# Hybrid mixer: the last two decays in a row and followed by the silu of z, the group sums between the two blocks of pair 16

**Trace summary.** The page is one execution under the profiler, slowest core; times in us unless marked ns, Lnnn a source line. Parts: engine busy times, 40 slices in busy tenths (PEclk is TensorE's granted clock), DMA queues, the critical chain, the costliest instruction groups (busy, mean ns, idle before and its releaser), DMA issues.

```text
span 1043.1 us, 18313 instructions
## 1 busy us (share of the span) xinstructions
PE 1033.4 (99%) x6526; PEld 931.3 (89%) x6526; DVE 798.7 (77%) x1226; ACT 618.4 (59%) x979; POOL 51.0 (5%) x70
## 2 busy tenths in 40 slices
PE   9999999999999999999999999999999999999997
PEld 7888888999999988888888888888998998888886
DVE  6888777789868888887766888776689578887763
ACT  7655555478878775565435566544467766556541
POOL 0200002100000000000111000011100000000021
PEclk9999999999999999999999999999999999999999
DMA  8866766559545666666865666676565456667671
GB/s 252 222 196 188 223 183 192 159 142 276 153 111 158 173 197 191 192 190 191 221 173 160 187 196 196 196 204 174 162 172 168 122 157 200 190 191 205 184 205 41
DMA packets 363299, 190.13 MB, mean 182 GB/s; under 512 B 6080, under 2 KB 360672, under 8 KB 363248
## 3 DMA queue, kind: packets, MB, share of 16 engines
q1 hardware_dynamic: 362848, 188.79, 64.1%
q0 software_dynamic: 256, 0.59, 0.3%
q10 hardware_dynamic: 144, 0.10, 0.1%
HBM read 187.86 MB, written 1.07 MB: 181 GB/s over the span
## 4 chain that ended last, share of the span: by engine, by line
PE 93%; DVE 3%; ACT 2%; issue 1%; SPq 1%; DMA 1%; DVEq 0%; ACTq 0%
PE psum L269 44%; PE psum L278 23%; PE psum L239 6%; PE psum L243 6%; PE psum L240 6%; PE psum L1834 1%; PE psum L254 1%; PE psum L1839 1%; PE psum L257 1%; PE psum L1763 1%; ACT whi L223 1%; DMA raw<-in_ffn_gate 1%; SPq L193 0%; DVE wlo L228 0%; PE psum L1123 0%
## 5 line engine op out<-in xcount | busy, mean ns | idle before, releaser
L228 DVE TENSOR_TENSOR wlo<-raw,whi 128x1024 fp32r<-128x1024 f32 (+1 forms) x322 | 415.3, 1307 | 68.9 <-ACT whi L223 67.4
L223 ACT ACTIVATE whi<-raw 128x1024 fp32r<-128x1024 f32 (+1 forms) x322 | 352.2, 1112 | 23.9 <-PE psum L243 19.3
L269 PE MATMUL psum<-xn,whi 128*128 128x512 f32 x1328 | 317.4, 391 | 0.0
L269 PEld LDWEIGHTS psum<-xn,whi 128*128 128x128 f32 x1328 | 244.3, 188 | 47.4
L278 PEld LDWEIGHTS psum<-xn,wlo 128*128 128x128 f32 x1328 | 170.3, 191 | 6.5
L278 PE MATMUL psum<-xn,wlo 128*128 128x256 f32 x1328 | 172.3, 283 | 0.0
L269 PE MATMUL psum<-hid,whi 128*128 128x512 f32 x704 | 166.5, 390 | 0.0
L269 PEld LDWEIGHTS psum<-hid,whi 128*128 128x128 f32 x704 | 129.9, 188 | 25.7
L239 PE MATMUL psum<-xn,whi 128*128 128x256 f32 x416 | 104.4, 289 | 0.0
L240 PE MATMUL psum<-xn,whi 128*128 128x256 f32 x416 | 101.9, 283 | 0.0
L636 ACT ACTIVATE arena<-arena 128x256 f32<-128x256 f32 x88 | 36.8, 418 | 107.2 <-DVE arena L713 107.2
(11 more groups left out here) (251 smaller groups left out, 979.6 us busy)
## 6 DMA issues: line engine op xcount, KB each, us to landing
raw<-in_ffn_down SPq DMA_DIRECT2D x64, 704.0 KB, 4.6
raw<-in_ffn_gate SPq DMA_DIRECT2D x87, 512.0 KB, 3.9
raw<-in_ffn_up SPq DMA_DIRECT2D x87, 512.0 KB, 4.0
raw<-in_hyb_w_in SPq DMA_DIRECT2D x36, 512.0 KB, 4.8
raw<-in_dif_w_qkv SPq DMA_DIRECT2D x24, 512.0 KB, 4.3
raw<-in_hyb_w_out SPq DMA_DIRECT2D x16, 512.0 KB, 4.8
raw<-in_dif_w_o SPq DMA_DIRECT2D x8, 512.0 KB, 3.9
hid<-cs_rows SPq DMA_DIRECT2D x4, 512.0 KB, 6.9
```

Source lines behind the costliest of these rows:

```text
L223: act.activation(whi[:, s, 0:k * P], raw[:, s, 0:k * P], ACT.Copy).then_inc(s_whi, 1)
L228: dve.tensor_tensor(wlo[:, s, 0:k * P], raw[:, s, 0:k * P], whi[:, s, 0:k * P].bitcast(F32), ALU.subtract).then_inc(s_wlo, 1)
L269: mm = pe.matmul(acc, tile_of(whi, s, k)[:, j, :], x[:, k0 + j, :, :], start=opens and j == 0, stop=closes and rest is not None and j == k ...
```

**Old kernel.**

| | before |
|---|---|
| time, median of 3 (lowest to highest) | 1044.61 us (1044.14 to 1045.49) |
| the profiled execution's own time | 1044.93 us |
| its span | 1043.1 us |
| TensorE matmuls busy | 1033.4 us (99%) |
| VectorE busy | 798.7 us (77%) |
| ScalarE busy | 618.4 us (59%) |
| chain that ended last | PE 93%, DVE 3%, ACT 2% |

**Computes.**

```python
def ssd_mixer(z, xbc, dt_raw, conv_w, conv_b, dt_bias, a_log, d_skip, norm_w):
    ...
    y = ssd_chunked(xa, dt, a, bm, cm)      # decay = exp(masked differences of cumulative sums), per head
    y = y + d_skip[:, None] * xa
    y = y.reshape(bsz, l, SSD_WIDTH)
    yg = (y * jax.nn.silu(z)).reshape(bsz, l, 2, 512)
    yg = rms_norm(yg, norm_w.reshape(2, 512))           # each of the two groups by itself
    return yg.reshape(bsz, l, SSD_WIDTH)

def rglru_mixer(gate, xb, ...):
    xb = causal_dwconv(xb, conv_w, conv_b)
    r_t = jax.nn.sigmoid(blocks(xb, w_ra) + b_ra)
    i_t = jax.nn.sigmoid(blocks(xb, w_ix) + b_ix)
    log_a = -8.0 * r_t * jax.nn.softplus(-lam)
    a_t = jnp.exp(log_a)
    u = jnp.sqrt(-jnp.expm1(2.0 * log_a)) * (i_t * xb)
    h = scan(h = a_t * h + u)
    return jax.nn.gelu(gate) * h

# layer 0: h += 0.5 * ffn;  h += hybrid;  h += 0.5 * ffn      layer 1: the same with attention for the hybrid
z, xbc, dt_raw, gate_b, x_b = jnp.split(rms_norm(h) @ hyb_w_in, HYB_SPLITS, axis=-1)
h = h + jnp.concatenate([ssd_mixer(...), rglru_mixer(...)], axis=-1) @ hyb_w_out
```

**Patch.**

`decay(6)` and `decay(7)` both move to step 14 of ScalarE, directly followed by the two `silu_z`; the second four `gates` go from step 14 to step 15, behind its split. On VectorE the last two `decay_products` move to step 15, `lru_ix(1)` to step 16, `gate_y` of the first three pairs of tiles from step 16 to 15, and `take_y(6)`, `take_y(7)` and `gate_y(3)` from step 17 to 16. On TensorE the group sums move from behind pair 16 to between its two blocks.

```diff
@@ -1147,7 +1147,7 @@
                 after[9 + 2 * k] += [lambda hd=hd: head_y(hd) for hd in range(4 * k, 4 * k + 4)]
             for k, s in enumerate((9, 10, 12, 13)):
                 after[s] += [lambda k=k: lru_gates(2 * k), lambda k=k: lru_gates(2 * k + 1)]
-            after[16] += [group_sums]
+            middle[16] += [group_sums]
             for j in range(18):
                 read_out(pe, p0 + j - 2)
                 for m in range(2):
@@ -1320,14 +1320,15 @@
                 todo[max(j + 3, 4)] += [lambda j=j: conv_silu(j)]
             todo[6] += [take_sums]
             todo[6] += [factors]
-            for m in range(8):
+            for m in range(6):
                 todo[8 + m] += [lambda m=m: decay(m)]
             todo[12] += [lambda t=t: gates(t) for t in range(4)]
             todo[13] += [lambda t=t: decay_of_lru(t) for t in range(4)] + [lambda t=t: tanh_of_lru(t) for t in range(4)]
-            todo[14] += [lambda t=t: gates(t) for t in range(4, 8)]
-            todo[15] += [lambda: convert_hi_half(16, 0), lambda: silu_z(0), lambda: silu_z(1), lambda: convert_hi_half(16, 1)]
+            todo[14] += [lambda: decay(6), lambda: decay(7), lambda: silu_z(0), lambda: silu_z(1)]
+            todo[15] += [lambda t=t: gates(t) for t in range(4, 8)]
+            todo[15] += [lambda: convert_hi_half(16, 0), lambda: convert_hi_half(16, 1)]
             todo[16] += [lambda: square_y(0), lambda: square_y(1), lambda: square_y(2)]
-            todo[16] += [lambda: convert_hi_half(17, 0), lambda: square_y(3), lambda: convert_hi_half(17, 1)]
+            todo[16] += [lambda: square_y(3), lambda: convert_hi_half(17, 0), lambda: convert_hi_half(17, 1)]
             todo[17] += [lambda: group_rms(0), lambda: group_rms(1)] + [lambda t=t: y_hi(t) for t in range(4)]
             todo[17] += [lambda: convert_hi_half(18, 0), lambda: convert_hi_half(18, 1), lambda: mult_of_lru(0)]
             todo[18] += [lambda t=t: y_hi(t) for t in range(4, NL)]
@@ -1555,18 +1556,18 @@
                 todo[j + 2] += [lambda j=j: conv_taps(j)]
             todo[2] += [scaled_dt]
             todo[3] += [softplus_u]
-            for m in range(8):
+            for m in range(6):
                 first_work[9 + m] += [lambda m=m: decay_products(m)]
-            for m in range(8):
+            for m in range(6):
                 first_work[11 + m - m % 2] += [lambda m=m: take_y(m)]
             first_work[12] += [lambda: take_x(2)]
             first_work[14] += [lambda: take_x(3)]
             todo[13] += [lambda: lru_ix(0)]
             todo[14] += [lambda: lru_mult2(0)]
-            todo[15] += [lambda: lru_ix(1)]
-            first_work[16] += [lambda: convert_lo_half(16, 0)] + [lambda k=k: gate_y(k) for k in range(3)]
-            first_work[16] += [lambda: convert_lo_half(16, 1)]
-            first_work[17] += [lambda: gate_y(3)]
+            first_work[15] += [lambda: decay_products(6), lambda: decay_products(7)]
+            todo[15] += [lambda k=k: gate_y(k) for k in range(3)]
+            first_work[16] += [lambda: lru_ix(1), lambda: convert_lo_half(16, 0), lambda: convert_lo_half(16, 1)]
+            first_work[16] += [lambda: take_y(6), lambda: take_y(7), lambda: gate_y(3)]
             first_work[18] += [lambda: y_rrms(0), lambda: y_norm(0)]
             for t in range(1, 4):
                 first_work[18] += [lambda t=t: y_norm(t), lambda t=t: y_lo(t - 1)]
```

**Estimate beforehand.** TensorE was taken to bound the stretch, first really waiting at the first output blocks for VectorE's last remainders of y. The delay passed on whole: 1044.6 + 1.5 = 1046.1 us, 1044.2 to 1047.3 in 8 of 10 cases.

**Effect.** The kernel needs nearly the same time, 0.21% more.

| | before | after |
|---|---|---|
| time, median (lowest to highest), 19 runs each | 1044.47 us (1043.74 to 1045.49) | 1046.76 us (1045.71 to 1047.49) |
| ratio to the kernel before, 95% interval | 1 | 1.0021 (1.0015 to 1.0027) |
| the profiled execution's own time | 1044.93 us | 1046.76 us |
| its span | 1043.1 us | 1045.0 us |

A forecast was written before the change was run, and what follows sets the result against it.

The forecast's parts named there:

- The main cause: VectorE, step 18: the read of pair 16 waits for the pair's later end and delays group 0's reciprocal, 1.3 to 1.6 us.
- Same work on TensorE: TensorE: moving the group sums between pair 16's blocks leaves the same matmuls, so its work stays.
- The sums, forecast about 3 us sooner: TensorE, pair 16: both group sums, placed between its two blocks, come about 3 us sooner.
- The same 11.15 us from the reciprocal's transpose to the last remainder: VectorE, transpose at 316.35 to last remainder of y at 327.50: same work in the same order.
- the delay passed on whole: First output blocks: TensorE already waited for y's last remainder, so the whole delay adds to the time, 1044.6 + 1.5 us.
- The delay of the read: VectorE, pair 16: read not before about 317.0, transpose at about 317.7 to 317.9, 1.3 to 1.6 us later.
- some tenths: ScalarE: longer work ahead of pair 15's rounding may cost some tenths of a us more, with no later spare waiting.
- The saved table load: ScalarE: one table load fewer, but what counts is when VectorE has made y's last remainders, not the number of loads.
- The strongest other side: Output blocks: if pair 16's read doesn't hold normalisation, at most about 1.6 us won, 1043.0 us; over 0.2% faster given 0.07.

**Why the prediction was right, and which term was too small.**

The change was forecast at 1046.1 us (1044.2 to 1047.3), 1.5 us slower, by one mechanism: the group sums between the blocks of pair 16 delay the end of that pair, VectorE's read of the pair then holds the normalisation of y, and TensorE already waits for y at the first output blocks. It took 1046.76 us, 2.3 us more than the 1044.47 us of the kernel before, ratio 1.0021. The most likely of the three outcomes was given as within 0.2%, and the measured ratio, with its interval of 1.0015 to 1.0027, lies at the edge of that and just above it: the outcome that came had been given 0.25.

**The main cause is shown.** In the changed kernel VectorE idles 2.64 us for the end of pair 16 (317.58) before it can read it, while both roots that the next work needs were done at 315.68. Four further kernels isolate it:

| sums between the blocks of pair 16 | other reordering | read of pair 16 ahead of the reciprocal | time, us | TensorE's waits in the trace, us |
|---|---|---|---|---|
| no (before) | no | yes | 1044.4 | 1.63 |
| yes (after) | yes | yes | 1046.8 | 3.16 + 0.21 |
| no | yes | yes | 1044.4 | 1.36 + 0.21 |
| yes | no | yes | 1046.3 | 3.18 + 0.39 |
| yes | yes | no | 1043.3 | 0.28 + 0.21 |
| no | yes | no | 1044.5 | 1.36 + 0.21 |

The first number in the last column is the wait at the output blocks. The second is the wait ahead of pair 15, or, in the fourth row, that of the sums for a square. Both are worked out from the starts of the matmuls. The sums in the middle cost about 2 us with the read in its old place, and gain 1.2 us with the read behind the normalisation.

The Trainium skill says of this, in "Perfetto Trace Analysis", section "Tensor Engine Instruction (MATMUL, LD_WEIGHTS)", that VectorE and ScalarE are strictly first in, first out. By that rule a ready reciprocal can't pass a waiting read, and the trace agrees: the transpose started at 318.22, behind the read, with its own operand ready at 315.68.

**Same work on TensorE: held.** 6526 matmuls before and after. The sums, forecast about 3 us sooner, ran 2.55 us sooner (from 311.10 in place of 313.65).

**The same 11.15 us from the reciprocal's transpose to the last remainder, and the delay passed on whole: held.** It took 11.14 us. Later stretches gave nothing back: TensorE resumed 1.86 us later, and the span grew by 1.9 us.

**The delay of the read: too small, and this is the step that was mis-sized.** Its start was put at no earlier than 317.0 and the transpose at 317.7 to 317.9. They came at 317.62 and 318.22, so the transpose was 1.87 us later than before, where 1.3 to 1.6 us had been forecast. The estimate took the time at which the next matmul had started before (316.92) as the end of the pair. Four things are missing in that:

- A matmul's row ends after its successor's has begun. Pair 16's last remainder ends at 317.58, and the next matmul starts at 317.42; the read begins 0.04 us behind the end: 0.20 us in all.
- The matmuls of the second block run slower at first behind the sums. Its remainders start 316.46 - 311.10 = 5.36 us behind the sums' start, not 3.27 + 1.92 = 5.19 us: 0.17 us. (Behind pair 16 the sums cost the same, but there it fell on pair 17.)
- TensorE waits 0.21 us for the rounding of pair 15. This had been left in the range as "some tenths".
- The trace of the kernel after ran 0.12 us late already at 299.6, before the first difference told on TensorE. That is a difference between two executions and not the change's.

Together this is 0.70 us: 316.92 + 0.70 = 317.62.

**The saved table load bought nothing by itself.** Of the two decays only the last changed its step; the other stood in step 14 before. ScalarE's second decay, load and `silu` now stand ahead of pair 15's rounding, which starts at 299.53 in place of 299.11 while TensorE wants the rounded block at about 300.6. With the sums put back and all else of the change kept, the kernel took 1044.43 us, as before. The 0.21 us lost at pair 15 is balanced by 0.27 us less waiting at the output blocks.

The Trainium skill prices a switch of tables, in "ScalarE: Activation LUTs", section "What ACT_TABLE_LOAD costs", at about 1.28 us for the load and 1.38 us for a drain, 2.66 us in all. The trace of the changed kernel bears out the load alone: the last exponential ended at 296.31 and `silu` began at 297.62, as ScalarE's timeline shows.

```profile
295.68 0.63 ACT L1245 ACTIVATE arena<-arena 128x512 f32<-128x512 f32 x1
296.33 1.28 ACT L1284 ACT_TABLE_LOAD   x1
297.62 2.01 ACT L1284 ACTIVATE arena<-arena 128x1024 f32<-128x1024 f32 x2
```

The whole switch took 1.31 us.

**The strongest other side was sized well.** It said that, if the read did not hold the normalisation, at most about 1.6 us could be won, for 1043.0 us. TensorE's wait was 1.63 us, and with the read moved away the changed kernel took 1043.30 us. The waits in its trace fall from 1.63 to 0.49 us, by 1.14 us, and the time by 1.1 us.

**The other half microsecond: a clock that fell in some executions, seen in one trace.** The medians of before and after differ by 2.29 us, and the waits at these places explain 1.74 us. The rest does not lie in the two profiled executions: TensorE's granted clock stayed at full speed through these waits in both, and they differ by 1.83 us. It shows between the executions of the changed kernel. Nine of its 19 had a mean granted clock of 0.998 and a median of 1046.21 us, 1.74 us above the kernel before; the other ten had 0.995 to 0.997 and a median of 1047.25 us. The kernel before shows no such split: in 33 executions, 12 at 0.997 have a median of 1044.34 us and 21 at 0.998 or more one of 1044.52 us, and none is lower. With the group sums alone moved, two of 11 executions had 0.995 and 0.996 and took 1047.73 and 1047.93 us, while the other nine have a median of 1046.23 us. The first of these two was profiled. Its busy times in three stretches, where the last three figures are the granted clock, the DMA share and GB/s, and TensorE's rows of the same place:

```profile
326.20:329.60 3.40, 2.43 (x14) 1.65 (x13) 3.02 (x8) 2.53 (x6) 0.00 (x0) 1.00 0.87 254
329.60:333.00 3.40, 3.40 (x18) 3.40 (x17) 3.40 (x4) 3.37 (x6) 0.00 (x0) 0.50 0.10 30
333.00:335.00 2.00, 2.00 (x19) 2.00 (x18) 2.00 (x5) 2.00 (x4) 0.00 (x0) 1.00 0.87 254
```

```profile
329.64 1.05 PE L243 MATMUL psum<-hid,wlo 128*128 128x256 f32 x4
332.20 1.00 PE L243 MATMUL psum<-hid,wlo 128*128 128x256 f32 x4
```

Right behind 3.18 us of waits the clock was at the lower of its two levels (1.2 GHz in place of 2.4 GHz) for 3.4 us. The step from 329.64 to 332.20 took 2.56 us in place of 1.44 us, and the one to the next remainders, at 334.94, 2.74 us in place of 2.40 us: 1.46 us lost at this place. That the ten executions of the changed kernel lost their time in the same way is likely, but not shown, as none of them was profiled; and the same length of waits does not always bring it, since the profiled execution of the changed kernel waited 3.16 us and kept its clock.

**What to carry to other kernels.**

When work is slid in between two pieces on the engine that bounds, list who waits for the end of the second piece as well as who waits for the moved work. In an engine that works in order, a read of that second piece, itself not urgent, can stand ahead of the urgent work. Here that turned a gain of 1.1 us against the kernel before into a loss of 2.3 us; move the read along with the sums. And measure the waits of a pipelined engine by the distances of its starts: the view of waits showed 0.4 us where 1.63 us were lost.

**What the runs showed of the hardware that had not been expected.**

The first matmul of a weight block behind the sixteen of the group sums started its successor 0.30 us later, where 0.12 us is usual in the block (314.36 to 314.66, then 314.78). That is 0.18 us of TensorE once, and it is there in the kernel before as well, behind pair 16 (316.92 to 317.22). The weight blocks are multiplied in the rounded format fp32r and the sums in plain fp32; whether the change of format is the reason was not tested.

Waiting on TensorE may cost more than its own length: in one trace, that of the kernel with the group sums alone moved, the granted clock fell to 1.2 GHz for 3.4 us directly behind 3.18 us of waits, and 1.46 us more were lost. In the trace of the kernel before, which waits 1.63 us there, and in that of the changed kernel with the read moved, which waits 0.28 us there, it stayed at 2.4 GHz.
